# Two-layer decoder trunk on one core: where weight splits, square sums, residual updates and sliding-window keys are placed

## The edit

Six things move: the splits of the second and third unit after a climb (`early`, `late`), the pair sums (kept in the first climb alone), the order of the three chunk updates in `add_to_trunk`, the splits for the climb between the layers, the sliding-window keys and first two queries (into `br0`), and dummy matmuls.

```diff
+        def has_pairs(l, name):
+            return l == 0 and name == "mix_pre"
# ScalarE
+                if l > 0:
+                    next_unit(l, "misc", 0, 0)
...
                 next_unit(l, "nsa", 0, 0)
+                next_unit(l, "nsa", 1, 0)
                 copy_rows(l, "mix_pre")
...
                 next_unit(l, "ffin", 1, 0)
+                next_unit(l, "ffin", 2, 0)
                 copy_rows(l, "ffn_pre")
...
+                elif b == 0:
+                    for k in range(4):
+                        next_unit(l, "br0", k, 0)
+                        if k == 1:
+                            group_keys(l, SWA, PJ_K["swa"])
+                        if k == 2:
+                            stage_queries(l, SWA, 0)
+                            stage_queries(l, SWA, 1)
# TensorE
-                    keep_busy(10)
+                    keep_busy(13)
...
+                    if not paired_sums:
+                        chunk_sums(l, name, kt)
+                        if kt < lag:
+                            keep_busy(3 - kt)
# VectorE, row_stats
                 if early is not None:
-                    next_unit(l, *early, 0)
+                    split_rest(l if of is None else of, early, 0)
...
+                if late is not None:
+                    split_rest(l if of is None else of, late, 0)
                 dve.wait_ge(rbc_ready, at + 1)
# VectorE, add_to_trunk
                     if c < KT:
                         scaled_chunk(l, name, c)
-                    if 0 < c <= KT:
-                        added_chunk(l, name, c - 1)
+                    if pre is not None and c > 0:
+                        gained_rest(of, pre, c - 1)
...
+                    if c < KT:
+                        added_chunk(l, name, c)
...
-                    if pre is not None and c > 1:
-                        gained_rest(of, pre, c - 2)
# VectorE, callers
-                row_stats(l, "mix_pre", D, early=("nsa", 0))
+                row_stats(l, "mix_pre", D, early=UB["nsa"] + 1, late=UB["nsa"] + 2)
...
-                row_stats(l, "ffn_pre", D, early=("ffin", 1))
+                row_stats(l, "ffn_pre", D, early=UB["ffin"] + 2, late=UB["ffin"] + 3)
...
-                    add_to_trunk(l, "ffn_post", "ffout", "mix_pre", ((1, 0), (3, 1)), l + 1)
+                    row_stats(l, "ffn_post", D, early=UB["misc"], late=UB["nsa"], of=l + 1)
+                    add_to_trunk(l, "ffn_post", "ffout", "mix_pre", pre_layer=l + 1)
```

More of the change, by code:

```diff
@@ L111 @@
 ADDED = ("mix_post", "xa_post", "ffn_post")
-PAIRED = ("mix_pre", "xa_pre", "ffn_pre")
 NPAIR = KT // 2 - 1
@@ L511, in pair_at @@
         def pair_at(l, name, m):
-            return (l * len(PAIRED) + PAIRED.index(name)) * NPAIR + m + 1
+            return m + 1
+        def has_pairs(l, name):
+            return l == 0 and name == "mix_pre"
         def rows_at(l, name):
@@ L739, in power @@
                                                 ALU.add).then_inc(summed, 1)
-                for m in range(NPAIR if name in PAIRED else 0):
+                for m in range(NPAIR if has_pairs(l, name) else 0):
                     pool.wait_ge(squared, l * NSQ + SQB[name] + 2 * m + 2)
@@ L823, in square_chunk @@
                 sq = l * NSQ + SQB[name] + c
-                if name not in PAIRED or c == 0:
+                if not has_pairs(l, name) or c == 0:
                     act.wait_ge(summed, sq + (2 if c == 0 else 1))
@@ L966, in attend @@
                 if ps is not SEL:
-                    if ps.grouped:
+                    if ps is WIN:
                         group_keys(l, ps, key_chunk)
-                    if items:
+                    if items and ps is not SWA:
                         stage(0)
@@ L972, in attend @@
                 for s in range(ps.steps + 6):
-                    for n in range(1, items):
+                    for n in range(2 if ps is SWA else 1, items):
                         if ps.staged_at(n) == s:
@@ L1116, in _ @@
                     gained_chunk(l, "mix_pre", c)
-                    if c == 1:
+                    if c == 1 and l == 0:
                         next_unit(l, "misc", 0, 0)
@@ L1125, in _ @@
                 for k in range(len(NSA_AT)):
-                    if k > 0:
+                    if k > 1:
                         next_unit(l, "nsa", k, 0)
@@ L1189, in _ @@
                     next_unit(l, "xkv", k, 0)
[L1190 to L1193, removed]
+                    if k >= 2:
+                        act.wait_ge(trunk_new, trunk_at(l, "mix_post", k - 2))
+                        gained_chunk(l, "xa_pre", k - 2)
                     evac(l, "xkv", k, 0, 0, proj_x[:, 2 + k, 0:M])
@@ L1224, in ff @@
                     nc.scalar.activation(a_hi[:, bass.ds(j, 1), :], work[:, 0, :], ACT.Copy).then_inc(split_high, 1)
-                    next_unit(l, "ffin", 2, j)
+                    if not isinstance(j, int):
+                        next_unit(l, "ffin", 2, j)
                 ff(0)
@@ L1391, in climb @@
                 lag = 2
+                paired_sums = has_pairs(l, name)
                 for kt in range(KT):
[L1393 to L1397, removed]
+                    if paired_sums:
+                        if kt % 2 == 1 and kt >= 3:
+                            pair_sums_of(l, name, (kt - 3) // 2)
+                        if kt == KT - 1:
+                            chunk_sums(l, name, KT - 2)
+                            chunk_sums(l, name, KT - 1)
                     terms(first, kt)
@@ L1795, in gain, with row_stats @@
                 return gains[:, bass.ds(l * NG + (GB[name] + c), 1)]
-            def row_stats(l, name, width, between=(), early=None):
+            def row_stats(l, name, width, between=(), early=None, late=None, of=None):
                 at = l * NNORM + NB_OF[name] + 1
@@ L1815, in row_stats @@
                                             ALU.add).then_inc(ms_ready, 1)
-                dve.sem_inc(summed, 1 + 2 * NPAIR if name in PAIRED else 1)
+                dve.sem_inc(summed, 1 + 2 * NPAIR if has_pairs(l, name) else 1)
                 if early is not None:
-                    next_unit(l, *early, 0)
+                    split_rest(l if of is None else of, early, 0)
                 dve.wait_ge(rstd_ready, at)
@@ L1884, in add_to_trunk @@
                 of = l if pre_layer is None else pre_layer
-                for c in range(KT + 1 if pre is None else KT + 2):
+                for c in range(KT + 1):
                     if c < KT:
                         scaled_chunk(l, name, c)
-                    if 0 < c <= KT:
-                        added_chunk(l, name, c - 1)
+                    if pre is not None and c > 0:
+                        gained_rest(of, pre, c - 1)
                     for at, unit in between:
-                        if at == c:
+                        if at == c and at > 0:
                             split_rest(of, unit, 0)
-                    if pre is not None and c > 1:
-                        gained_rest(of, pre, c - 2)
+                    if c < KT:
+                        added_chunk(l, name, c)
+                    for at, unit in between:
+                        if at == c and at == 0:
+                            split_rest(of, unit, 0)
             def by_rows(l, name, k, j, n, dst, by):
@@ L2107, in nsa_rest @@
                                             ALU.subtract).then_inc(nsa_out, 1)
-                if ps.grouped and ps is not SEL:
+                if ps is WIN:
                     group_keys(l, ps, key_chunk)
                 if ps.sink:
-                    nc.vector.tensor_copy(head_now[:, :, :], head_sink[:, bass.ds(l * H, H), :])
                     dve.sem_inc(sink_added, 4 * HB[ps.name])
-                if items:
+                if items and ps is not SWA:
                     stage(0)
@@ L2170, in branch @@
                     latent_rest(l, 2)
+                elif b == 0:
+                    body(0, 0)
+                    body(1, 0)
+                    nc.vector.tensor_copy(head_now[:, :, :], head_sink[:, bass.ds(l * H, H), :])
+                    group_keys(l, SWA, PJ_K["swa"])
+                    body(2, 0)
+                    stage_queries(l, SWA, 0)
+                    body(3, 0)
+                    stage_queries(l, SWA, 1)
                 else:
@@ L2393, in _ @@
                 row_stats(l, "mix_post", D, (("xkv", 0), ("xkv", 1)))
-                add_to_trunk(l, "mix_post", "wout", "xa_pre", ((1, UB["xkv"] + 3), (2, UB["xq"]), (3, UB["xq"] + 1)))
+                add_to_trunk(l, "mix_post", "wout", "xa_pre", ((0, UB["xkv"] + 3), (1, UB["xq"]), (3, UB["xq"] + 1)))
                 row_stats(l, "xa_pre", D)
@@ L2434, in _ @@
                     next_unit(l, "ffout", n, 0)
-                row_stats(l, "ffn_post", D)
                 if l + 1 < L:
-                    add_to_trunk(l, "ffn_post", "ffout", "mix_pre", ((1, 0), (3, 1)), l + 1)
```

(3 more changed lines are left out.)

## The computation

```python
for l in range(DEPTH):
    h = rmsnorm(x, mix_norm_pre[l])
    (... four mixers' inputs ...) = split_columns(h @ w_in[l])     # NSA, sliding window, MLA, forgetting
    branches = (y_nsa, y_swa, y_mla, y_fox)
    merged = sum(sigmoid(h @ w_gate[l, i]) * (y @ w_branch[l, i]) for i, y in enumerate(branches))
    x = x + rmsnorm(merged @ w_out[l], mix_norm_post[l])
    hx = rmsnorm(x, xa_norm_pre[l])
    y = memory_cross_attention(hx, rmsnorm(mem, xa_mem_norm[l]), xa_w_q[l], xa_w_kv[l], xa_w_o[l])
    x = x + rmsnorm(y, xa_norm_post[l])
    hf = rmsnorm(x, ffn_norm_pre[l])
    gu = hf @ ffn_w_in[l]
    x = x + rmsnorm((silu(gu[..., :D_FF]) * gu[..., D_FF:]) @ ffn_w_out[l], ffn_norm_post[l])
```

## Where the time went without the edit

| What | Value |
|---|---|
| median of three runs | 2594.37 us |
| profiled execution | 2596.74 us, span 2594.9 us |
| TensorE busy | 2437.7 us, 94% |
| VectorE, ScalarE, GpSimd busy | 59%, 44%, 5% |
| chain that ended last | TensorE 81%, VectorE 10%, ScalarE 4%, issue 4% |
| granted clock, 320 to 330 us | 0.84 |
| granted clock, 946 to 960 us | 0.81 |
| granted clock, 1295 to 1318 us | 0.85 |
| granted clock, whole run | 0.97 |

### Its profile

The page is one execution under the profiler, slowest core; times in us unless marked ns, Lnnn a source line. Parts: engine busy times, 40 slices in busy tenths (PEclk is TensorE's granted clock), DMA queues, the critical chain, the costliest instruction groups (busy, mean ns, idle before and its releaser), DMA issues.

```text
span 2594.9 us, 37597 instructions
## 1 busy us (share of the span) xinstructions
PE 2437.7 (94%) x13276; PEld 2007.8 (77%) x13276; DVE 1518.7 (59%) x3235; ACT 1136.4 (44%) x2267; POOL 135.0 (5%) x194
## 2 busy tenths in 40 slices
PE   6998899999999889999989998999999988999998
PEld 4887787788877678888868877878878776788886
DVE  5668776772775555552275786767447566455422
ACT  4456564643544532222243564646346445222222
POOL 3000000000002100000010000000000112000000
PEclk8999999999999889999999999999999989999999
DMA  4321122123124113333322211221321420233332
GB/s 110 98 90 34 50 62 61 58 65 97 42 89 123 30 53 96 95 95 95 87 74 74 82 33 57 66 66 50 81 74 50 130 65 25 81 97 97 94 97 69
DMA packets 343959, 193.96 MB, mean 75 GB/s; under 512 B 29825, under 2 KB 339206, under 8 KB 343174
## 3 DMA queue, kind: packets, MB, share of 16 engines
q1 hardware_dynamic: 340512, 178.02, 24.0%
q0 software_dynamic: 2224, 13.67, 1.5%
q10 hardware_dynamic: 1078, 0.36, 0.1%
HBM read 184.69 MB, written 7.34 MB: 74 GB/s over the span
## 4 chain that ended last, share of the span: by engine, by line
PE 81%; DVE 10%; ACT 4%; issue 4%; POOL 1%; DVEq 0%; POOLq 0%; ACTq 0%
PE acc L1257 63%; PE o_acc L1257 5%; PE turn L1461 3%; PE scores L1257 3%; ACT w_hi L797 2%; DVE w_lo L1788 1%; PE turn L1257 1%; DVE ring L2065 1%; PE scores L1446 1%; DVE ring L1873 1%; DVE p_lo L1906 1%; PE scores L1447 1%; DVE trunk L1879 1%; PE scores L1506 1%; PE scores L1325 1%
## 5 line engine op out<-in xcount | busy, mean ns | idle before, releaser
L1788 DVE TENSOR_TENSOR w_lo<-w_f,w_hi 128x1024 fp32r<-128x1024 f32 x336 | 412.0, 1226 | 563.4 <-ACT w_hi L797 563.1
L1257 PE MATMUL acc<-h_hi,w_hi 128*128 128x512 f32 x1680 | 670.7, 399 | 21.3 <-DVE w_lo L1788 9.3
L1257 PE MATMUL acc<-h_lo,w_hi 128*128 128x512 f32 x1680 | 664.7, 396 | 0.0
L1257 PE MATMUL acc<-h_hi,w_lo 128*128 128x512 f32 x1680 | 663.9, 395 | 0.0
L797 ACT ACTIVATE w_hi<-w_f 128x1024 fp32r<-128x1024 f32 x336 | 353.8, 1053 | 295.7 <-PE acc L1257 268.3
L1257 PEld LDWEIGHTS acc<-h_hi,w_hi 128*128 128x128 f32 x1680 | 321.1, 191 | 85.7 <-DVE w_lo L1788 11.0
L1257 PEld LDWEIGHTS acc<-h_hi,w_lo 128*128 128x128 f32 x1680 | 320.4, 191 | 66.8
L1257 PEld LDWEIGHTS acc<-h_lo,w_hi 128*128 128x128 f32 x1680 | 321.2, 191 | 59.8
L853 ACT ACTIVATE p_hi<-turn 128x128 fp32r<-128x128 f32 (+3 forms) x356 | 149.6, 420 | 270.7 <-PE turn L1461 268.5
L1906 DVE TENSOR_TENSOR p_lo<-turn,p_hi 128x128 fp32r<-128x128 f32 (+3 forms) x356 | 165.7, 466 | 73.2 <-ACT p_hi L853 72.6
L941 ACT ACTIVATE ring<-ring,neg_max 128x128 f32<-128x128 f32 (+2 forms) x352 | 188.9, 537 | 38.0 <-DVE neg_max L2065 37.2
(11 more groups left out here) (351 smaller groups left out, 3844.5 us busy)
## 6 DMA issues: line engine op xcount, KB each, us to landing
w_f<-in_ffn_w_in_dram SPq DMA_DIRECT2D x88, 512.0 KB, 3.8
w_f<-in_w_gate_dram SPq DMA_DIRECT2D x64, 512.0 KB, 4.0
w_f<-in_w_in_dram SPq DMA_DIRECT2D x62, 512.0 KB, 3.9
w_f<-in_w_branch_dram SPq DMA_DIRECT2D x32, 512.0 KB, 3.4
w_f<-in_ffn_w_out_dram SPq DMA_DIRECT2D x32, 512.0 KB, 4.0
w_f<-in_w_out_dram SPq DMA_DIRECT2D x16, 512.0 KB, 4.2
w_f<-in_ffn_w_out_dram SPq DMA_DIRECT2D x16, 384.0 KB, 3.4
x_spill<-trunk POOLq DMA_DIRECT2D x2, 2048.0 KB, 6.8
```

The source lines that it names most:

```text
L1257: ins = nc.tensor.matmul(dst, a, b, start=(n == 0 and not added), stop=(n == count - 1))
L1788: nc.vector.tensor_tensor(w_lo[:, u % 2, :], w_f32[:, u % 2, :], w_hi[:, u % 2, :].bitcast(F32), ALU.subtract).then_inc(w_ready, 1)
```

## On the chip

The edit saved 1.5% of the run time.

The changed kernel takes 2557.07 us in the median (2554.35 to 2557.82), against 2594.62 us before (four runs of each): a ratio of 0.9849, 95% interval 0.9834 to 0.9863. The profiled execution's span went from 2594.9 to 2554.9 us, 40.0 us less, and the difference is found stretch by stretch in the two traces.

A forecast was written before the change was run, and what follows sets the result against it. TensorE was taken to set the end nearly everywhere (94% busy). Feed-forward start 12, sliding window 11, climbs 14 and mixer projection 2, less 3, gave 36 us off, so 2558 us, range 2548 to 2570 us.

The forecast's parts named there:

- Sliding window: Sliding-window attention: staging queries under `br0` removes TensorE's 4.35 us wait and 1.5 us of lower clock; 5.5 us a layer, 11 in all.
- Fourth unit's weights split at the climb's end: Feed-forward start: earlier split removes a 4.47 us wait and 2.5 us of clock loss, leaving 1 us; 12 us in all.
- Feed-forward climbs: Climbs before the feed-forward: without pairs and with the new order, chunks come faster and the first sooner; 3 us each.
- Cross-attention climbs: Climbs before cross-attention: without pair sums and with the new update order, TensorE paces instead of VectorE; 2 us each.
- Between the layers and the mixer projection: Two splits leave VectorE's chunk loop between layers, 4.5 us; early third unit of the mixer projection, perhaps 1 us a layer.
- The allowance of 3 us against the sum: Loss booked for splits running beside GpSimd's root and for the last update's dependent pairs, about 3 us together.
- The strongest way to slower: Climbs: TensorE-paced sums every chunk and longer ScalarE queues bring later waits back, 5 us in all, near 2600 us; slower 0.01.

## Review

### Why the prediction was right, and which terms were off

The time was forecast at 2558 us and came at 2557.07. Its sum of 36 us stands against 37.55 us between the medians and 40.0 us between the profiled executions. The main cause is that TensorE, which sets the end nearly everywhere, lost its waits at a few seams, and with them the half-clock matmuls behind each: 14.1 us at the start of sliding-window attention, 12.2 us where the feed-forward begins, 7.4 us in cross-attention, 3.6 us between the layers, 3.0 us at the run's start. With the staging alone put back the two sliding-window stretches took 13.5 us longer and the kernel 2569.21 us. With the fourth unit's late split alone put back, the two feed-forward projections took 10.1 us longer from the third unit on; the kernel took 2562.53 us, 5.5 us more, as stretches that this leaves alone came out shorter in that run. The other three sums were not undone one by one.

- **Sliding window, forecast 11 us (a wait for queries and the half clock behind it, in both layers): right in kind, small in size.** The wait of 4.35 us per layer went, and the stretches got shorter by 8.0 and 6.1 us. About 1.7 us of the 8.0 (an estimate: 6.8 us at a clock of 0.50 before, 3.4 us after) came at its far end, by the latent norm, where no work was moved.
- **Fourth unit's weights split at the climb's end, forecast 12 us: right in kind, a little large.** From the third unit's first matmul to the first `ffout` matmul it gave 5.6 us in each layer (236.7 to 231.2 us), 11.1 us in all. Its wait of 4.47 us went, and the fifth unit waits 1.35 us where 1 us had been left for it. The half clock behind the wait was booked at 2.5 us a layer and was that in the kernel before (5.6 - (4.47 - 1.35)); with the late split put back it was 2.3 and 1.6 us.
- **Feed-forward climbs, forecast 3 us each from a faster chunk and an earlier first one: this term was mis-sized.** They gave 1.05 us each, from the rows' spread to the third unit's first matmul (27.40 to 26.35 us, and 27.37 to 26.32). The forecast took VectorE's new chunk at 2 us and TensorE's at 2.45; they are 2.15 and 2.52 us, and TensorE's is no better than the 2.43 us that VectorE took with pair sums before (two low parts in 4.87 us). The first matmul came 0.4 us sooner after the spread, not 1.3. The new order itself was worth 1.0 to 1.1 us (with the old order put back the first matmul came that much later), but the eight matmuls of the spread ran at half clock in the changed kernel, 0.21 us apart instead of 0.11, which gave 0.6 us of it back. The dummies ahead of the spread ran at half clock too, so it came 0.5 us later after the sums: that is why the feed-forward start gave 12.2 us and not 11.1 + 2.1.
- **Cross-attention climbs, forecast 4 us: 7.4 us over the stretch, 5.2 of them in the climbs.** The trace before had 2.8 us of wait for the second chunk and a half-clock stretch behind it in both layers; neither is left. The other 2.2 us came in the attention behind the climbs, where a half-clock stretch at its end was missing; no work was moved there, and in other runs with the same code it is there in some layers. As far as the runs show, that part is luck.
- **Between the layers and the mixer projection, forecast 4.5 + 2 us: 3.6 + 3.0 us.** The splits left VectorE's loop, as said, but the climb starts about 1 us later after the sums: GpSimd's root took 2.0 us beside VectorE's split where it took 1.02 us alone. The allowance of 3 us against the sum had named this. The 3.0 us at the run's start are uncertain, as other runs with the same code there spread over 3.1 us; a wait of 1.28 us for split weights did go there.
- **The strongest way to slower**, sums every chunk and longer queues that bring the waits back, didn't come: TensorE is busy 21.43 of 21.50 us in the climb, sums included.

The climb terms of the forecast (6, 4 and 4.5 us) add up to 14.5 and were entered as 14. The errors offset each other: the feed-forward part was forecast at 18 us (12 + 6) and gave 12.2 us, while the sliding window gave 3.1 us and cross-attention 3.4 us more than forecast. That the total is nearer than its terms is luck.

What the prediction had not seen is how the pair sums and the update order hang together. With the pair sums put back the kernel took 2573.91 us, with the old order 2575.57 us, with both 2576.32 us, each known to 8 or 9 us either way. The new order puts the trunk update where GpSimd's add holds it (1.78 instead of 0.69 us), so it loses with pair sums. ScalarE's new queue in cross-attention needs the trunk chunk early, so it loses with the old order: ScalarE waits 2.55 us for the chunk, VectorE's next split inherits that, and TensorE waits 3.4 us for the first low part. The old order also brought a wait of 1.1 us back ahead of the feed-forward climbs, and behind it the climb of layer 1 took 24.66 us at a clock of 0.86, against 21.49 us at 1.00. That GpSimd's hold on VectorE is the cost of the pair sums in a climb, and not the lower clock, was shown by filling TensorE's waits with dummies: the clock in the climb between the layers rose from 0.80 to 0.93, and the climb took 26.1 us as before (25.7); in the feed-forward climb of layer 1 it rose from 0.86 to 1.00, and the climb took 24.4 us as before (24.5).

On that hold the Trainium skill's page "SBUF — State Buffer", section "Who interferes with whom", says that a VectorE instruction with two SBUF inputs contends with a GpSimd instruction that reads SBUF. By that rule the trunk update and the splits are exposed; the trace agrees, with 1.78 against 0.69 us for the one and a root of 2.0 against 1.02 us beside the other.

On the clock, the Trainium skill's page "TensorE: Matmul & The Clock Gate", section "What's actually happening", says that TensorE's clock is passed at half or full rate according to how busy the engine has been. The trace agrees: starts 0.42 or 0.23 us apart, the slower ones behind a wait such as that of 4.47 us.

What stays open: how much of the 5.2 us in the cross-attention climbs belongs to the update order, how much to ScalarE's queue and how much to the splits there, which moved one chunk earlier, as the three were not tried apart; the splits between the layers and for the mixer projection, which were not undone; and the dummies ahead of the climb, which were not tried alone.

### What to carry to other kernels

Where one engine sets the end nearly everywhere, list its longest waits by what ended them and move the work that ends them into an earlier stage in which that engine is busy; put the clock lost behind the wait into the sum, and look for the next unit's wait, which takes over part of it. Before moving a sum off a helper engine, see which of VectorE's instructions that helper holds: the same add costs more when it meets the one that the next chunk hangs on. Undo the parts of such a change one at a time and together, and in the trace as well as in the time; here two parts that look like two gains showed none apart, and each was undone with the rest of the change around it.

### What the runs showed of the hardware that was not expected

- A dense climb of one-column sums, dummies and products ran at 1.00 of the clock with a length of 21.49 to 21.51 us in all three places, while climbs with waits took 22.1 to 23.3 us before. With the old update order the same dense climb, behind a wait of 1.15 us, took 24.66 us at 0.86 in layer 1 and 21.49 us in layer 0.
- Half-clock stretches behind equal waits had unequal lengths: 11 and 7 matmuls behind the same 4.47 us of wait in the two layers of the run with the late split put back.
- GpSimd's root of 128 x 4 elements took 1.98 and 2.00 us beside VectorE's split of 128 x 1024, and 1.02 us alone; VectorE's split was not slowed (1.22 us).
